# Two column-tile layouts in the long cores: u_a by own rows and rows ahead, the output product by 1024 columns

**Profiler page.** One profiled execution on the slowest core, in us unless ns is written; L12 is line 12 of the kernel. 1 busy time (PEld: TensorE's weight loads), 2 busy tenths in 40 slices (PEclk: granted clock), 3 DMA queues, 4 the chain that ended last, 5 costly groups with the idle time before them and its releaser, 6 DMA issues.

```text
span 457.7 us, 5097 instructions; the slowest of 8 cores (454.6 to 457.7 us)
## 1 busy us (share of the span) xinstructions
PE 424.0 (93%) x1780; PEld 236.6 (52%) x1780; DVE 250.6 (55%) x369; ACT 182.2 (40%) x244; POOL 34.5 (8%) x68
## 2 busy tenths in 40 slices
PE   6599999999999999999999999999999998699940
PEld 2357365375657566655565656464747383123310
DVE  2537645237373846474757465748373846652434
ACT  4432443342636451535543626363535443421110
POOL 1220101001010101020101010101000000000002
PEclk9889999999999999999999999999999999979995
DMA  7999999995999999989999999999999999999922
GB/s 198 320 340 339 310 349 327 336 312 150 317 288 309 286 318 274 280 278 268 353 341 339 323 323 332 323 335 315 292 335 313 313 326 347 336 323 330 339 88 50
DMA packets 40019, 137.01 MB, mean 299 GB/s; under 512 B 4787, under 2 KB 7075, under 8 KB 39730
## 3 DMA queue, kind: packets, MB, share of 16 engines
q1 hardware_dynamic: 37106, 131.82, 89.4%
q10 hardware_dynamic: 2480, 3.11, 2.2%
q0 software_dynamic: 400, 1.67, 1.5%
HBM read 135.96 MB, written 0.62 MB: 298 GB/s over the span
## 4 chain that ended last, share of the span: by engine, by line
PE 81%; DMA 8%; DVE 4%; SPq 2%; issue 1%; ACT 1%; DVEq 0%; ACTq 0%
PE ps L653 31%; PE ps L594 13%; PE ps L595 12%; PE ps L596 12%; PE ps L648 6%; DMA sb_long_tail_raw<-row_w 4%; DMA sb_all_raw<-ub_w 4%; PE ps L606 2%; PE ps L608 2%; PE ps L607 2%; SPq L539 1%; PE ps L698 1%; SPq L547 1%; DVE sb_long_z L1134 1%; DVE sb_long_z L1133 1%
## 5 line engine op out<-in xcount | busy, mean ns | idle before, releaser
L594 PE MATMUL ps<-sb_long_x_s,sb_long_hi 128*128 128x512 f32 x256 | 104.3, 408 | 7.8 <-DVE sb_long_x_s L872 6.8
L596 PE MATMUL ps<-sb_long_x_s,sb_long_lo 128*128 128x512 f32 x256 | 102.1, 399 | 0.0
L595 PE MATMUL ps<-sb_long_x_s,sb_long_hi 128*128 128x512 f32 x256 | 102.0, 399 | 0.0
L653 PE MATMUL ps<-sb_all_raw,sb_long_x_own 128*64 128x512 f32 x448 | 100.3, 595 | 0.0
L594 PEld LDWEIGHTS ps<-sb_long_x_s,sb_long_hi 128*128 128x128 f32 x256 | 48.6, 190 | 32.9 <-DVE sb_long_x_s L872 9.3
L653 PEld LDWEIGHTS ps<-sb_all_raw,sb_long_x_own 128*64 128x64 f32 x448 | 32.4, 137 | 58.5 <-issue 58.1
L596 PEld LDWEIGHTS ps<-sb_long_x_s,sb_long_lo 128*128 128x128 f32 x256 | 48.6, 190 | 11.8
L595 PEld LDWEIGHTS ps<-sb_long_x_s,sb_long_hi 128*128 128x128 f32 x256 | 48.6, 190 | 11.1 <-issue 0.2
L872 DVE TENSOR_TENSOR sb_long_lo<-sb_all_raw,sb_long_hi 128x1024 fp32r<-128x1024 f32 x32 | 39.1, 1221 | 22.1 <-ACT sb_long_hi L725 22.1
L937 DVE SCALAR_TENSOR_TENSOR sb_long_gx<-sb_long_i_tanh,sb_long_conv_x 128x512 f32<-128x512 f32 x16 | 11.1, 692 | 58.1 <-ACT sb_long_i_tanh L767 58.1
L766 ACT ACTIVATE sb_long_r_tanh<-ps,sb_long_bias_ri 128x512 f32<-128x512 f32 x16 | 11.0, 690 | 70.0 <-PE ps L608 65.3
(11 more groups left out here) (106 smaller groups left out, 427.2 us busy)
## 6 DMA issues: line engine op xcount, KB each, us to landing
sb_all_raw<-row_w SPq DMA_DIRECT2D x190, 512.0 KB, 14.5
sb_all_raw<-ub_w SPq DMA_DIRECT2D x32, 512.0 KB, 14.0
sb_long_tail_raw<-row_w SPq DMA_DIRECT2D x18, 512.0 KB, 15.7
sb_all_raw<-long_x SPq DMA_DIRECT2D x8, 512.0 KB, 10.8
sb_long_small_raw<-lru_w ACTq DMA_DIRECT2D x15, 128.0 KB, 6.8
sb_long_pool_w<-pool_w ACTq DMA_DIRECT2D x1, 1024.0 KB, 14.0
sb_long_bias<-b_merge SPq DMA_DIRECT2D x8, 128.0 KB, 11.9
sb_long_tanh_a<-ln_g POOLq DMA_DIRECT2D x1, 512.0 KB, 9.0
```

Of the source, the lines that this page charges most:

```text
L594: pe.matmul(out, hi, b.x_s[:, k, 0:r.u], start=k == 0, stop=False)
L595: pe.matmul(out, hi, b.x_s[:, k, r.u:], start=False, stop=False)
L596: ins = pe.matmul(out, lo, b.x_s[:, k, 0:r.u], start=False, stop=k == DT - 1)
L653: ins = pe.matmul(out, x, w, start=begin, stop=end)
```

**Old kernel.**

- median of 3 runs: 459.67 us (458.98 to 463.19)
- the profiled execution: 459.61 us
- its span, slowest core: 457.7 us (core 5)
- spans of the cores: 454.6 to 457.7 us, core 7 454.9 us
- TensorE busy, core 5: 424.0 us, 93%
- VectorE, ScalarE, GpSimd busy, core 5: 250.6, 182.2, 34.5 us
- moved by core 5's DMA: 137.01 MB, mean 299 GB/s

**Computes.**

```python
proj = x @ w_in                       # u_a | gate_a | u_b | gate_b | m_a | m_b
# branch a: means over 2, 4, 8, 16 rows, less the row itself, mixed by group
diff = pooled(u_a) - u_a              # each row needs up to 15 rows before it
y_a = (diff @ pool_w) * pool_scale * silu(gate_a)
# branch b: convolution over 4 rows, gates, a linear recurrence over all rows
xc = conv(u_b); r, i = sigmoid(xc @ wa + ba), sigmoid(xc @ wx + bx)
h = scan(a(r), b(r, i, xc)); y_b = h * silu(gate_b)
merged = sigmoid(m_a + b0) * (y_a @ w_proj_a) + sigmoid(m_b + b1) * (y_b @ w_proj_b)
y = layernorm(2**0.25 * x + merged @ w_out) * ln_g + ln_b
```

**Patch.** It touches the long cores alone. The short core keeps its steps, its order and its blocks.

- **u_a.** The 80-column product becomes two. The own 64 rows go like every other row product, even and odd K tiles to the two halves of the bank (L653). The rows ahead go as products of 32 columns (16 rows ahead and 16 that are not used), with K tile k at PSUM partitions 32 (k % 4) onward, in a turn bank: a new step `look` after every fourth block, 8 matmuls each, four steps in all. The weights stay the same blocks; a block is now held until its `look` is done.
- **diff.** VectorE copies all 128 partitions of the own rows' bank unsummed, ScalarE copies the look bank to `ua_look` (which shares the place of `silu_a` and `z`); the averaging product sums them, with 8 matmuls a panel instead of 4. The last 15 rows, which are an output, are summed by one more VectorE addition on 32 partitions into `bias`.
- **out becomes pair.** A block is one K tile by 1024 columns (`wide(w_out)`), both matmuls with the same rows, the first 512 columns to partitions 0 to 63, the others to 64 to 127. So each bank holds finished sums and nothing is added across halves. There are 2 units of 16 blocks instead of 4 of 8; the first 8 blocks of both go first (they need merged panels 0 and 1 alone), then the other 8 of each.
- **The normalisation** lies on 128 partitions by 1024 columns: 2 sums and 2 statistics in place of 4, a small matmul with `fold` (halved identities) that averages the two halves' moments, then 4 VectorE operations over 512 columns. ScalarE and GpSimd no longer take a panel. y goes out in four stores, two from SyncE's queue and two from ScalarE's.
- **Loads.** gamma and beta come as two half-broadcasts each, with the same bytes. Only the rows of x stay after m_a 1. gamma goes into `bias` after the first part of proj_b's panel 0, `fold` (64 KB) and beta into the place of u_b's operand after the second part of it.

```diff
+LONG_LAST = PROJ_B_LAST + [("pair", q, 0) for q in range(PANELS // 2)]
+PAIR_EARLY = 8
+LOOK_EVERY, LOOK_TILES, LOOK_ROWS = 4, 4, 32
...
+        if edges:
+            self.todo.sort(key=lambda x: 0 if x[0] == "mix" or x[2] != "pair" else 1 if x[4] < PAIR_EARLY else 2)
...
+            if kind == "u_a" and self.r.halves and h % LOOK_EVERY == LOOK_EVERY - 1:
+                self.step(("look", p, h // LOOK_EVERY))
...
-            if kind == "u_a":
+            if kind == "u_a" and not r.halves:
                 ins = pe.matmul(bank[0:r.xo], b.x_own[:, k, :], w, start=first and a == 0, stop=last and a == 1)
                 continue
-            x = b.x_own[:, k, r.look:] if kind in TANH else {"proj_a": b.ya_s, "proj_b": b.yb_s, "out": b.m_s}[kind][:, k, :]
+            if kind == "pair":
+                k = h
+            x = b.x_own[:, k, r.look:] if kind in ON_X else {"proj_a": b.ya_s, "proj_b": b.yb_s, "out": b.m_s, "pair": b.m_s}[kind][:, k, :]
             out = bank[OWN * a:OWN * (a + 1)] if r.halves else bank[0:tok]
...
+    def look(p, part):
+
+        if p:
+            pe.wait_ge(s.turn_taken, plan.at["turn", "gate_b", 0] + 1)
+        for h in looked_at(part):
+            w = raw_block(b, plan, plan.at["block", "row", "u_a", p, h])
+            for a in range(2):
+                k = 2 * h + a
+                to = slice(k % LOOK_TILES * LOOK_ROWS, (k % LOOK_TILES + 1) * LOOK_ROWS)
+                ins = pe.matmul(ps[to, BANK_TURN[1 - p], :], b.x_own[:, k, 0:LOOK_ROWS], w[:, a * PANEL:(a + 1) * PANEL],
+                                start=k < LOOK_TILES, stop=k >= DT - LOOK_TILES)
+        return ins
...
+                if r.halves:
+                    ins = pe.matmul(out, b.ua_look[:, cols], b.mean[:, GROUPS + i // 2, :], start=False, stop=True)
...
+    if r.halves:
+        pe.wait_ge(s.moments_ready, 1)
+        pe.wait_ge(s.fold_landed, 16)
+        pe.matmul(ps[:, BANK_TURN[0], 0:2], b.fold[:, :], b.moments[:, :], start=True, stop=True).then_inc(s.moments_folded, 1)
...
+            if r.halves:
+                last_own, last_upper = slice(OWN - LOOK_ROWS, OWN), slice(P - LOOK_ROWS, P)
+                then(dve.tensor_copy(b.ua_tok[:, cols], ps[:, BANK_ROW[u % 2], :]), s.last_rows)
+                dve.tensor_tensor(b.bias[last_own, p, :], ps[last_own, BANK_ROW[u % 2], :], b.ua_tok[last_upper, cols], ALU.add).then_inc(s.row_val, 1)
+                return
...
+        if kind == "pair":
+            z = b.z[:, p * PANEL:(p + 1) * PANEL]
+            dve.wait_ge(s.block_used, plan.done[j])
+            dve.wait_ge(s.rows_landed, 16)
+            then(dve.scalar_tensor_tensor(out=z, in0=z, scalar=ALPHA, in1=ps[:, BANK_ROW[u % 2], :], op0=ALU.mult, op1=ALU.add), s.out_step)
+            mark(dve.bn_stats(b.stats[:, p, :], z), s.z_stats)
             return
...
+    if r.halves:
+        folded = ps[:, BANK_TURN[0], 0:2]
+        dve.wait_ge(s.moments_folded, 1)
+        then(dve.tensor_tensor(b.off[:, :], b.moments[:, 0:1], folded[:, 0:1], ALU.subtract), s.rest_step)
+        dve.scalar_tensor_tensor(out=b.var[:, :], in0=b.off[:, :], scalar=b.off[:, 0:1], in1=folded[:, 1:2], op0=ALU.mult, op1=ALU.add).then_inc(s.var_ready, 1)
+        mark(dve.tensor_copy(b.shift[:, :], folded[:, 0:1]), s.rest_step)
+        dve.wait_ge(s.dev_ready, 1)
+        then(dve.reciprocal(b.rstd[:, :], b.dev[:, :]), s.rest_step)
+        dve.wait_ge(s.norm_landed, 64)
+        for q in range(PANELS // 2):
+            cols = slice(q * PANEL, (q + 1) * PANEL)
+            z = b.z[:, cols]
+            then(dve.scalar_tensor_tensor(out=z, in0=z, scalar=b.shift[:, 0:1], in1=b.gamma[:, cols], op0=ALU.subtract, op1=ALU.mult), s.rest_step)
+            dve.scalar_tensor_tensor(out=z, in0=z, scalar=b.rstd[:, 0:1], in1=b.beta[:, cols], op0=ALU.mult, op1=ALU.add).then_inc(s.normed, 1)
+        return
...
-                pool.dma_start(b.gamma, io["ln_g"].partition_broadcast(r.tok)).then_inc(s.norm_landed, 16)
-                pool.dma_start(b.beta, io["ln_b"].partition_broadcast(r.tok)).then_inc(s.norm_landed, 16)
-                pool.dma_start(b.rows[:, :], io[r.name + "_x_rows"]).then_inc(s.rows_landed, 16)
+                pool.dma_start(b.z[:, :], io[r.name + "_x_rows"]).then_inc(s.rows_landed, 16)
+            if i == plan.at["end", plan.at["unit", "proj_b", 0, 0]]:
+                pool.wait_ge(s.row_val, plan.at["unit", "m_b", PANELS - 1, 0] + 1)
+                norm_load(b.gamma, 0)
+            if i == plan.at["end", plan.at["unit", "proj_b", 0, 1]]:
+                pool.wait_ge(s.block_used, plan.done[plan.at["block", "u_b", DT - 1, UB_PARTS - 1]])
+                pool.dma_start(b.fold[:, :], io[r.name + "_fold"]).then_inc(s.fold_landed, 16)
+                norm_load(b.beta, 1)
```

More of the change, by code:

```diff
@@ L245, in ranks @@
                 last[self.at["block", *b]] = i
-        order = sorted(last, key=lambda j: last[j])
-        self.last_use = {i: j for j, i in last.items()}
-        self.done = {j: k + 1 for k, j in enumerate(order)}
+            elif s[0] == "look":
+                for h in looked_at(s[2]):
+                    last[self.at["block", "row", "u_a", s[1], h]] = i
+        self.last_use = sorted(set(last.values()))
+        self.done = {j: self.last_use.index(i) + 1 for j, i in last.items()}
         self.is_split = [b[0] == "u_b" and not self.r.raw_ub or b[0] == "x" or b[0] == "row" and b[1] in self.r.split_kinds for b in self.blocks]
@@ L369, in inputs_of @@
     s = {"x_rows": (P, PW) if r.halves else (r.tok, D),
-         "keep": (P, r.starts), "mean": (r.xo, GROUPS, r.tok)}
+         "keep": (P, r.starts), "mean": (P, 2 * GROUPS, r.tok) if r.halves else (r.xo, GROUPS, r.tok)}
     if not r.older:
@@ L681, in turn @@
                 i = 4 * p + a
-                ins = pe.matmul(bank[:, a * tok:(a + 1) * tok], b.ua_tok[:, i * P:(i + 1) * P], b.mean[:, i // 2, :], start=True, stop=not r.samples)
+                out, cols = bank[:, a * tok:(a + 1) * tok], slice(i * P, (i + 1) * P)
+                ins = pe.matmul(out, b.ua_tok[:, cols], b.mean[:, i // 2, :], start=True, stop=not r.samples and not r.halves)
+                if r.halves:
+                    ins = pe.matmul(out, b.ua_look[:, cols], b.mean[:, GROUPS + i // 2, :], start=False, stop=True)
                 if r.samples:
@@ L699, in turn @@
         ins.then_inc(s.turn_done, 1)
-    do = {"u_b": u_b, "gates": gates, "row": row, "mix": mix, "turn": turn}
+    do = {"u_b": u_b, "gates": gates, "row": row, "look": look, "mix": mix, "turn": turn}
     for i, (what, *which) in enumerate(plan.steps):
@@ L996, in out_upper @@
             dve.wait_ge(s.rows_landed, 16)
[L997 to L1000, removed]
+        return dve.scalar_tensor_tensor(out=dst, in0=dst, scalar=ALPHA, in1=ps[0:tok, BANK_ROW[u % 2], :], op0=ALU.mult, op1=ALU.add)
     def sum_(u):
@@ L1317 @@
     shared = {
-        "ub_w": tiles(u_b), "row_w": np.concatenate([panels(of_kind[k]) for k in ROW_BLOCKS]),
+        "ub_w": tiles(u_b), "row_w": np.concatenate([panels(of_kind[k]) for k in ROW_BLOCKS if k != "pair"] + [wide(a["w_out"])]),
         "lru_w": np.ascontiguousarray(np.concatenate([a["lru_wa"], a["lru_wx"]], axis=2)),
@@ L1353 @@
         rows = stream[r.hist:]
-        mine = {"x_rows": np.concatenate([rows[:, :PW], rows[:, PW:]]) if r.halves else rows, "mean": mean, "keep": np.broadcast_to(keep, (P, r.starts))}
+        if r.halves:
+            looks = np.zeros((P, GROUPS, r.tok), f)
+            for q in range(LOOK_TILES):
+                looks[q * LOOK_ROWS:q * LOOK_ROWS + r.look] = mean[:r.look]
+            mean = np.concatenate([np.concatenate([mean[r.look:], mean[r.look:]]), looks], axis=1)
+        mine = {"x_rows": two_high(rows) if r.halves else rows, "mean": mean, "keep": np.broadcast_to(keep, (P, r.starts))}
         if r.older:
@@ L1358 @@
             mine |= {"x_own": x}
+        if r.halves:
+            mine |= {"norm": np.stack([two_high(a[n].reshape(1, D)).reshape(2, 1, PW) for n in ("ln_g", "ln_b")]), "fold": np.tile(np.eye(OWN, dtype=f) / 2, (2, 2))}
         if r.samples:
```

104 lines of the change are left out of this document (68 added, 36 removed).

**Outcome.** Run time stayed within half a per cent, down by 0.32%.

Median 458.17 us (457.24 to 460.71, 17 executions) against 459.58 before (458.14 to 463.19, 17 executions). The ratio is 0.9968, 95% interval 0.9955 to 0.9982: 0.3% faster, within 1%. The forecast was 456.8.

A forecast was written before the change was run, and what follows sets the result against it. TensorE was taken to pace the long cores: 457.7 - 3.8 (u_a) - 3.3 (end) = 450.6, up to 453.9 with the moved loads. So core 7's 454.9 sets the time, plus 1.9 gives 456.8 us, range 455.2 to 460.2.

The forecast's parts named there:

- The bound by core 7: Whole kernel: the slowest span can fall by 2.8 us before unchanged core 7, ending at 454.9, sets the time.
- u_a's products: Long cores before 110 us: own rows 14.0 us, rows ahead 7.0; u_a in all -3.8 us on TensorE.
- the changes of layout: Look steps: 8 changes between 64 and 32 columns, taken at 0.15 us each, 1.2 in all.
- the averaging products: The diff turn of u_a: twice as many records, +1.9 us, 32 records in 3.8 us.
- two at a time: Rival, chance 0.08: rows ahead run in pairs and cost 14.0 us; time 459.5, up to 462.8 with the loads.
- one at a time: Rival, chance 0.05: a 32-column product holds the array like an 80-column one; rows ahead cost 27.9 us, time 473.4.
- The stream must follow ... the slack can take that: Weight stream after u_a: ring places come free 3.8 us sooner; the DMA's 8 us slack in 100 to 200 us covers it.
- the moved loads at nothing: Last quarter: gamma, beta and fold are 3.3 us of transfer, costing up to 3.3 if DMA binds, nothing if TensorE does.
- the stream keeps the end: Rival, chance 0.16: DMA saturated, u_a's gain lost, moved loads +3.3, end -3.3; span 457.7, time 459.6.
- the sign of this rival: TensorE's waits for tail blocks: if they grow by 4 us or more, the stream set the end.
- The end: Long cores after the last output matmul: normalisation on 128 partitions gives -3.3 us, between -2.7 and -3.9.
- the fold: Small matmul in the final normalisation: between 0.1 and 1.08 us, taken at 0.5, plus 0.2 for the subtraction.

**Why the prediction was right, and where it was off.**

- **The bound by core 7: right as a ceiling, wrong as what sets the time.** The largest cut in the slowest span was to be 2.8 us; it was about 1.4 us in time. Core 7 did not move by the change (454.9 and 455.6; 473.2 and 473.8 on another chip). But it set the time in 6 of 17 executions only, and in the other eleven a long core ended last, which the prediction itself named as a sign of being wrong.
- **u_a's products: right.** Look steps 7.7 us with the changes of layout in them, for 7.0 + 1.2; the averaging products 32 records in 3.6 us (from 100.42 to the next burst at 104.03), for 3.8. At the last release 3.6 us were left in core 5 of a forecast of 3.8, 3.0 on the mean of the long cores and 0.5 in core 3. The neighbours do overlap four deep, and the rivals "two at a time" and "one at a time" fall. The Trainium skill (TensorE: Matmul & The Clock Gate, "The mechanism") has matmuls start and end in program order; applied to the two records of each matmul, as I did, this would leave only two at a time, and four records inside 0.64 us speak against that reading. No run here shows the order of whole matmuls broken. With the 2.38 that the same page gives for three column tiles ("Measured speedup vs the span model") the look steps would have come to 8.8 us plus changes, an estimate; 7.7 with them was measured.
- **The step that failed: "The stream must follow ... the slack can take that", and with it the moved loads at nothing.** The slack in 100 to 200 us did take it: at 200 us the DMA was 1.29 MB ahead. But the forecast needed that lead at the end, and it was lost between 250 and 340 us, where the long cores moved 312 GB/s for 324. TensorE's saving arrived at 396.80 in core 5 and was turned into waits for the last ten blocks, 4.7 us for 1.9. This is the rival "the stream keeps the end", which had 0.16: for core 5 it said 457.7 with the moved loads at full price, the forecast 450.6 to 453.9, and 455.4 was measured. The rows for it stood in the prediction (share 0.99 to 1.00, two waits for tail blocks), and I priced it against by comparing 320 with 333 GB/s. A rate 4% under another one was not room. The waits grew by 2.8 us in core 5, under the 4 that the prediction set as the sign of this rival, so that sign was set too high.
- **The moved loads: they make blocks late; their price here is open.** By bytes, beta and fold (0.59 MB) took exactly the lead that the weights had at 380 us (0.57 MB). At lower clocks late blocks came almost only in the kernels that load them late, up to 2.1 us in a core. But all queues together were only 0.7 us ahead at 380 us, so with the loads elsewhere the stream might have ended no sooner. The forecast took this term at 0 and its bound at 3.3 us, and no run at a clock near 0.97 measured it.
- **The end: right in sum.** -2.9 us (15.5 to 12.6) for a forecast of -3.3. The bounds that the prediction takes for the fold, 0.1 to 1.08 us, give -2.7 to -3.7, and not -3.9. The stretch to the last VectorE operation gave 3.5: fold and subtraction took 0.7 (444.49 to 445.19), as taken, and from the aggregate's start to the last operation's end it is 4.7, as summed. Behind it, with the stores, 0.6 us came back, where I put nothing.
- **The sign and the size in all.** 0.3% for 0.6%: long cores at 451 to 456 with core 7 among the slowest, in place of core 7 alone. That core 7 (median 455.5) and the slowest long core (median 456.1) lie so close together is why the time came within the range: the number is luck in so far as it was reckoned from core 7 alone. On chips with a lower clock, where mostly TensorE held the end, the same change was worth 1.2 to 1.5%.

**What to carry to other kernels.**

Where cores run different programs, the gain of a change to some ends at the slowest of the others; read their spans before anything else. A saving on one engine has to be followed to the end of the core: look at the first late release behind it, in every core (here 3.6 us were left in core 5, 0.5 in core 3), and then at what the engine waits for next. When both an engine and a stream run full, ask for the stream's lead in bytes, at several times: here it was 1.3 MB at 200 us and 0.2 at 340, while the share stayed at 0.99. A load that is moved into the last stretch takes its bytes from that lead.

**What was not expected of the hardware.**

- The same change was worth 0.3% at a mean granted clock of 0.96 to 0.98 and 1.2 to 1.5% at 0.88 to 0.93. At the lower clock the slowest core's DMA share was 0.91 for 0.99, and it waited for no block at the end.
- The order of the column tiles, with the same matmuls, is worth a factor of 2.8 (21.8 us against 7.7).
- With most of the seven long cores' row loads halved, every core's mean granted clock was 0.01 to 0.05 higher, though TensorE did the same matmuls. This is four executions on one chip, and many of the matmuls had other values, so the cause isn't shown.
